# Half of tile 1's expert rows are weighted and summed on VectorE instead of TensorE

### What is the reference?

```python
def block(args):
    xb, idxb, gb = args                      # 128 tokens
    ub = jnp.take(u, idxb, axis=0)
    act = jax.nn.gelu(jnp.einsum('td,thkd->thk', xb, ub), approximate=False)
    vb = jnp.take(v, idxb, axis=0)
    return jnp.einsum('thk,thkd->td', gb * act, vb)
```

### What was edited?

For the slots 128, 130, ... 254 (`ON_DVE`, 64 slots of tile 1) ScalarE no longer builds a diagonal: it makes the Gelu and multiplies it by the gate into one column of `wgts`. VectorE multiplies the `v` half by that column and adds it to `acc` (128x1024), one instruction for each such slot, placed directly behind the dot product of the slot after it. TensorE skips these slots. A buffer that held such a slot is free when its sum is done (`summed`) and not when TensorE is done (`used`). The copy out of `wide` at tile 1's end becomes an addition of `wide` and `acc`. The number of gathers, of dots and of Gelus stays, and so do the order of the slots and the buffers they use.

```diff
+ON_DVE = frozenset(range(128, 256, 2))
+WCOL = 16
...
         def wait_free(engine, g):
 
-            if g < RING:
+            held = [i for i in range(g) if spot(i) == spot(g)]
+            if held and held[-1] in ON_DVE:
+                engine.wait_ge(summed, n_dve(held[-1] + 1))
+            elif held:
+                engine.wait_ge(used, 1 + n_pe(held[-1] + 1))
+            elif g < RING:
                 engine.wait_ge(used, 1)
...
                 elif kind == "gather":
                     _, t, k, n = step
                     for i in range(n):
-                        products(t, k + i)
+                        if t * SLOTS + k + i not in ON_DVE:
+                            products(t, k + i)
...
+            def weight_of(g):
+
+                s, n = spot(g), n_dve(g + 1)
+                t, k = divmod(g, SLOTS)
+                act.wait_ge(gate_done, QH * t + k // (SLOTS // QH) + 1)
+                act.wait_ge(dot, g + 1)
+                af(acts[:, 1, s:s + 1], acts[:, 0, s:s + 1], ACT.Gelu).then_inc(gel, 1)
+                if n > WCOL:
+                    act.wait_ge(summed, n - WCOL)
+                act.wait_ge(gel, g + 1)
+                c = (n - 1) % WCOL
+                af(wgts[:, c:c + 1], acts[:, 1, s:s + 1], ACT.Copy, scale=gate[:, t, k:k + 1]).then_inc(ready, 1)
...
                     for g in range(t * SLOTS + k, t * SLOTS + k + n):
-                        spread_gate(g)
-                        weigh(g)
+                        if g in ON_DVE:
+                            weight_of(g)
+                        else:
+                            spread_gate(g)
+                            weigh(g)
...
                                             acts[:, 0, s:s + 1]).then_inc(dot, 1)
+                    if g - 1 in ON_DVE:
+                        add_up(g - 1)
+
+            def add_up(g):
+
+                n = n_dve(g + 1)
+                c = (n - 1) % WCOL
+                dve.wait_ge(ready, n)
+                v_row = rows_at[spot(g)][:, D:2 * D]
+                if n_dve(g) == n_dve(g // SLOTS * SLOTS):
+                    ve.tensor_scalar(acc[:, :], v_row, wgts[:, c:c + 1], None, ALU.mult).then_inc(summed, 1)
+                else:
+                    dve.wait_ge(summed, n - 1)
+                    ve.scalar_tensor_tensor(out=acc[:, :], in0=v_row, scalar=wgts[:, c:c + 1], in1=acc[:, :],
+                                            op0=ALU.mult, op1=ALU.add).then_inc(summed, 1)
...
-                    ve.tensor_copy(h2[:, t, :], wide[:, :]).then_inc(drained, 1)
+                    last = (t + 1) * SLOTS
+                    dve.wait_ge(used, 1 + n_pe(last))
+                    dve.wait_ge(dot, last)
+                    if n_dve(last) > n_dve(t * SLOTS):
+                        dve.wait_ge(summed, n_dve(last))
+                        ve.tensor_tensor(h2[:, t, :], wide[:, :], acc[:, :], ALU.add).then_inc(drained, 1)
+                    else:
+                        ve.tensor_copy(h2[:, t, :], wide[:, :]).then_inc(drained, 1)
```

More of the change, by code:

```diff
@@ L335, in build @@
         diag = sb("diag", [P, WIDER, P])
+        wgts = sb("wgts", [P, WCOL])
+        acc = sb("acc", [P, D])
         junk = qpT[:, :, :].rearrange("p c t -> p (c t)").bitcast(BF16)
@@ L405, in build @@
         drained, fsq, fdone, out_done = sem("drained"), sem("fsq"), sem("fdone"), sem("out_done")
+        ready, summed = sem("ready"), sem("summed")
         top1_done, lb_diff = sem("top1_done"), sem("lb_diff")
@@ L443, in land_count, with n_pe, n_dve @@
             return 16 * sum(spot(i) == spot(g) for i in range(g + 1))
+        def n_pe(g):
+            return sum(i not in ON_DVE for i in range(g))
+        def n_dve(g):
+            return sum(i in ON_DVE for i in range(g))
         def wait_free(engine, g):
-            if g < RING:
+            held = [i for i in range(g) if spot(i) == spot(g)]
[4 more added lines that the diff above has]
+            elif g < RING:
                 engine.wait_ge(used, 1)
-            elif g < WIDE_FROM:
-                engine.wait_ge(used, 1 + g - RING + 1)
-            elif g < WIDE_FROM + WIDER - RING:
+            else:
                 engine.wait_ge(A_full, n_of("A", ("branch", 1, BRANCH_ORDER[-1], 3, 1, "gate")))
@@ L454, in wait_free @@
                 engine.wait_ge(pv_made, H * HALVES)
[L455 to L458, removed]
         block = ctx.enter_context(nc.Block())
@@ L539, in products @@
                 s = spot(g)
-                pe.wait_ge(dia, g + 1)
+                pe.wait_ge(dia, n_pe(g + 1))
                 for c in range(2):
@@ L762, in spread_gate @@
                 act.wait_ge(gate_done, QH * t + k // (SLOTS // QH) + 1)
-                wait_free(act, g)
+                turned = [i for i in range(g) if spot(i) == spot(g) and i not in ON_DVE]
+                if turned:
+                    act.wait_ge(used, 1 + n_pe(turned[-1] + 1))
                 af(diag[:, spot(g), :], ident, ACT.Copy, scale=gate[:, t, k:k + 1]).then_inc(wgt, 1)
@@ L770, in weigh @@
                 af(acts[:, 1, s:s + 1], acts[:, 0, s:s + 1], ACT.Gelu).then_inc(gel, 1)
-                act.wait_ge(wgt, g + 1)
+                act.wait_ge(wgt, n_pe(g + 1))
                 act.wait_ge(gel, g + 1)
                 af(diag[:, s, :], diag[:, s, :], ACT.Copy, scale=acts[:, 1, s:s + 1]).then_inc(dia, 1)
+            def weight_of(g):
[9 more added lines that the diff above has]
+                af(wgts[:, c:c + 1], acts[:, 1, s:s + 1], ACT.Copy, scale=gate[:, t, k:k + 1]).then_inc(ready, 1)
             for step in steps:
@@ L1229, in _ @@
                     t = step[1]
-                    dve.wait_ge(used, 1 + (t + 1) * SLOTS)
-                    dve.wait_ge(dot, (t + 1) * SLOTS)
-                    ve.tensor_copy(h2[:, t, :], wide[:, :]).then_inc(drained, 1)
+                    last = (t + 1) * SLOTS
[4 more added lines that the diff above has]
+                        ve.tensor_tensor(h2[:, t, :], wide[:, :], acc[:, :], ALU.add).then_inc(drained, 1)
+                    else:
+                        ve.tensor_copy(h2[:, t, :], wide[:, :]).then_inc(drained, 1)
                 elif kind == "last":
```

### What does the profiler show before the change?

One profiled execution on the slowest core, in us unless ns is written; L12 is line 12 of the kernel. 1 busy time (PEld: TensorE's weight loads), 2 busy tenths in 40 slices (PEclk: granted clock), 3 DMA queues, 4 the chain that ended last, 5 costly groups with the idle time before them and its releaser, 6 DMA issues.

```text
span 2030.5 us, 18965 instructions
## 1 busy us (share of the span) xinstructions
PE 1782.9 (88%) x5776; PEld 1063.3 (52%) x5776; DVE 1099.1 (54%) x2941; ACT 815.0 (40%) x2080; POOL 563.7 (28%) x516
## 2 busy tenths in 40 slices
PE   7999898999888889888899999988998779877776
PEld 5558887887545344444466666554554233322222
DVE  2004634113775788864643434467778997544444
ACT  2113225102443444345655554335445444433333
POOL 0000000000333433333333222343444445433331
PEclk8999999999899999998999999999999889999999
DMA  5322222253999999987999999999999999999996
GB/s 210 117 78 86 91 73 94 104 196 125 368 380 366 383 393 400 419 332 281 402 360 355 367 355 402 374 393 406 420 409 377 398 386 405 421 421 421 420 421 287
DMA packets 92949, 644.60 MB, mean 317 GB/s; under 512 B 10288, under 2 KB 11440, under 8 KB 16944
## 3 DMA queue, kind: packets, MB, share of 16 engines
q0 software_dynamic: 73728, 536.90, 65.8%
q1 hardware_dynamic: 18544, 104.39, 13.6%
q10 hardware_dynamic: 576, 2.10, 0.3%
HBM read 641.26 MB, written 2.10 MB: 317 GB/s over the span
## 4 chain that ended last, share of the span: by engine, by line
PE 55%; DMA 18%; DVE 17%; ACT 5%; issue 3%; POOL 0%; DVEq 0%; ACTq 0%; SPq 0%; POOLq 0%
PE bank L533 30%; PE wide L542 21%; DMA arena<-in_uv,arena 18%; DVE arena L987 4%; DVE arena L1173 2%; DVE arena L1170 2%; DVE arena L1192 1%; ACT diag L773 1%; PE wide L641 1%; DVE ys L1177 1%; DVE hT L987 1%; PE bank L555 1%; DVE arena L1215 1%; DVE arena L1217 1%; PE bank L657 1%
## 5 line engine op out<-in xcount | busy, mean ns | idle before, releaser
L542 PE MATMUL wide<-arena,diag 128*128 128x512 f32 x1632 | 781.3, 624 | 150.7 <-ACT diag L773 150.4
L510 POOL DMA_INDIRECT arena<-in_uv,arena x408 | 447.7, 1097 | 1264.9 <-PE wide L542 710.6
L987 DVE CUSTOM_DVE_ANT_0 arena<-arena 128x1024 f32<-128x1024 f32 x408 | 487.9, 1222 | 231.8 <-DMA arena<-in_uv,arena 230.8
L542 PEld LDWEIGHTS wide<-arena,diag 128*128 128x128 f32 x1632 | 310.9, 198 | 566.8 <-issue 301.5
L533 PE MATMUL bank<-hT,W 128*128 128x256 f32 (+2 forms) x1600 | 405.4, 409 | 6.9 <-ACT ys L864 4.5
L533 PEld LDWEIGHTS bank<-hT,W 128*128 128x128 f32 x1600 | 307.1, 193 | 109.4 <-issue 73.8
L770 ACT ACTIVATE acts<-acts 128x1 f32<-128x1 f32 x512 | 102.6, 200 | 584.6 <-DVE acts L987 584.2
L773 ACT ACTIVATE diag<-diag,acts 128x128 f32<-128x128 f32 x512 | 205.7, 402 | 49.0 <-ACT acts L770 2.2
L764 ACT ACTIVATE diag<-cst,arena 128x128 f32<-128x128 f32 x512 | 198.1, 387 | 0.1
L542 PE MATMUL wide<-hT,diag 128*128 128x512 f32 x208 | 105.9, 647 | 27.7 <-ACT diag L773 27.7
L533 PE MATMUL bank<-mx,W 128*128 128x256 f32 x512 | 115.2, 379 | 0.7 <-ACT mx L923 0.7
(11 more groups left out here) (165 smaller groups left out, 1469.2 us busy)
## 6 DMA issues: line engine op xcount, KB each, us to landing
W<-in_w_in SPq DMA_DIRECT2D x52, 1024.0 KB, 4.9
W<-in_w_pq SPq DMA_DIRECT2D x16, 1024.0 KB, 7.2
W<-in_w_br SPq DMA_DIRECT2D x24, 512.0 KB, 5.8
W<-in_w_out SPq DMA_DIRECT2D x8, 1024.0 KB, 8.5
arena<-in_uv,arena POOLq DMA_INDIRECT x408, 9.9
W<-in_w_kv SPq DMA_DIRECT2D x4, 1024.0 KB, 13.4
hT<-in_xT SPq DMA_DIRECT2D x4, 512.0 KB, 9.4
arena<-in_x SPq DMA_DIRECT2D x4, 512.0 KB, 6.8
```

The source lines that it names most:

```text
L510: pool.indirect_dma_start(rows_at[spot(g)], None, a["uv"], bass.IndirectOffsetOnAxis(ap=idx[:, t, k:k + 1], axis=0))\
L542: last = mm(wide[:, 512 * c:512 * c + 512], diag[:, s, :], rows_at[s][:, D + 512 * c:D + 512 * c + 512], start=False, stop=False, skip_gro ...
L987: ve.tensor_tensor_reduce(rows_at[s][:, 0:D], rows_at[s][:, 0:D], h2[:, t, :], 1.0, 0.0, ALU.mult, ALU.add, acts[:, 0, s:s + 1]).then_inc( ...
```

### How fast was the old version?

| | before |
|---|---|
| median of 3 runs | 2032.81 us (2032.6 to 2034.97) |
| profiled execution, its own time | 2032.27 us |
| its span | 2030.5 us |
| TensorE matmul busy | 1782.9 us (88%) |
| VectorE busy | 1099.1 us (54%) |
| ScalarE busy | 815.0 us (40%) |
| GpSimd busy | 563.7 us (28%) |
| moved by DMA | 644.60 MB, of it 536.90 MB by the indirect gathers |

### Faster or slower?

The kernel now needs 1.8% less time.

| | before | after |
|---|---|---|
| median | 2032.7 us (2027.02 to 2034.97, 4 runs) | 1995.89 us (1994.87 to 1996.57, 4 runs) |
| ratio to before, 95% interval | | 0.9824 [0.9806, 0.9841] |
| span of the profiled execution | 2030.5 us | 1993.6 us |
| TensorE matmul busy | 1782.9 us | 1696.8 us |
| VectorE busy | 1099.1 us | 1176.5 us |

The kernel is 1.8% faster. The gather and weight traffic is the same (644.60 and 644.57 MB), so the question is where 37 us went.

What follows compares the result with a forecast made beforehand. TensorE alone was taken to bound the branch projections, then DMA at 400 GB/s. Gains of 20 us there, 6 us attention, 1 us output projection and 2 us rest sum to 29 us: 2004 us, between 1990 and 2019 us.

Steps and rivals of the forecast that it cites:

- the removed work does not come back whole: Branch projections: TensorE loses about 29 slots or 50 us, but gathers are next in line, so the gain is 20 us.
- the ceiling of 400 GB/s: Gather rate taken as the DMA limit in tile 1, from its fullest stretch with 403 GB/s at a share of 1.00.
- 6 us from the attention part: Attention, 901 to 1026 us: floor 107 us for about 43 MB; 6 us of the possible 18 counted as gain.
- 3 us from the rest of tile 1: After the branch projections: output projection gains 1 us, already at 403 GB/s; the rest of tile 1 perhaps 2 us.
- Later tiles should only start sooner: Tiles after tile 1: unchanged in themselves, only starting sooner; no gain of their own counted.
- The rival of a slower kernel: Tile 1: VectorE waits for ScalarE's weight, 64 sums cost 1.29 us each, DMA-bound stretches return nothing; some 2045 us; slower: chance 0.04.
- the branch term: Branch projections, 1026 to 1250 us: about 81 MB at 400 GB/s takes 203 us, a gain of 20 us.

### Why was the prediction right, and where it was off?

**The main cause.** In the branch projections TensorE alone set the time: it was busy for all of 215 us at full granted clock. The change takes 29 slots of 1.72 us, 50 us, from it there. The stretch fell from 215.3 to 180.7 us, 34.6 of the 36.9 us between the two spans. With TensorE's work put back as products of zeros, and everything else as in the changed kernel, the stretch was again 215.3 us and the kernel 2034.5 us. With only these 29 slots moved the kernel took 0.986 of the time before [0.9837, 0.9884]; with only the other 35 moved, 0.9978 [0.9967, 0.9988].

**Right: the removed work does not come back whole, as DMA is next.** The prediction said that gathers would take over before TensorE's 50 us were won. They did: the DMA share rose from 0.93 to 1.01, the rate was 401 GB/s or more in every slice of 4 us between 1040 and 1200 us, where it had dipped to 205, and gathers of 14 to 15 us entered the chain. When TensorE was given still less to do there (busy 156 us instead of 172 us), the stretch stayed at 182.1 us, at 419 GB/s.

**Mis-sized: the ceiling of 400 GB/s.** The prediction took it from the fullest stretch of tile 1, the output projection with 403 GB/s at a share of 1.00, and so counted 20 us for the branch projections (81 MB at 400 GB/s are 203 us of its 224 us, 21 us less to be exact). They gave 34.6 us, because the gathers ran at 412 to 419 GB/s. In that output projection TensorE was busy for 55.00 of 55 us, so its 403 GB/s was the pace at which TensorE freed buffers and no limit of the DMA: with half of the slots taken from TensorE, the same six buffers carried 420 GB/s there. The ceiling stood elsewhere in the profile before. Of its 40 slices, that from 812 to 863 us moved 419 GB/s with six buffers, and those from 1726 to 1979 us moved 420 and 421 GB/s with ten. By 420 GB/s the term comes out near. The kernel before moved about 78 MB in these 215 us (in MB per us, 0.360 x 108.4 + 0.363 x 107.0); at 420 GB/s that takes 185 us, a gain of 30 us. The rest lies in transfers that no longer fall into the stretch: the kernel after moves about 75 MB in it (0.412 x 91.9 + 0.419 x 89.0). The Trainium skill, in "Perfetto Trace Analysis", section "Roofline", puts the practical ceiling of a single active core of this chip at about 120% of 358 GB/s, an estimate of 430 GB/s. By that estimate the 78 MB would take 181 us; the 419 to 421 GB/s of this case's fullest stretches stay somewhat below it.

**Wrong: 6 us from the attention part.** The prediction took what the transfers need at 400 GB/s as the floor there, 18 us under the measured length, and counted 6 of these 18 us, as waits and longer sums would keep some holes open. The part gave 0.9 us, which is within the scatter: two kernels with the same work there took 130.5 and 131.7 us. Neither engine's load sets the length. It was 131.4 us before, 132.0 us with TensorE's load kept and the sums added, 130.5 us with the change, and 129.7 us with the sums cut to 16 columns. In its place, argued from the waits and not shown by a run of its own, stand in-order hand-overs through ScalarE. In one group of the kernel after, the table load of 1.28 us for the gate's function, that for the square root and that for Gelu follow each other, VectorE waits 6.02 us for the weight and TensorE 3.79 us for the diagonal behind it.

**Wrong: 3 us from the rest of tile 1.** The prediction gave the output projection 1 us and what follows in the tile 2 us. Together, from the last gate product to tile 1's copy, they took 109.6 us instead of 106.1 us. VectorE's first product with `g_ffn` behind the output projection, in the norm, splits this into two parts:

| kernel | output projection | behind it, to tile 1's copy |
|---|---|---|
| before | 58.5 us | 47.6 us |
| only the 29 slots in the branch projections moved | 60.0 us | 45.9 us |
| only the other 35 moved | 55.1 us | 51.3 us |
| the change | 58.3 us | 51.3 us |
| the change, TensorE's work kept as products of zeros | 58.5 us | 51.5 us |
| the change, TensorE relieved further in the branch projections | 57.5 us | 50.2 us |
| the change, the attention part's sums made short | 57.4 us | 50.5 us |

The output projection gave 0.2 us, near the 1 us predicted. The part behind it, with the norm and the start of the top-k, took 50.2 to 51.5 us in all five kernels that sum its slots on VectorE and 45.9 and 47.6 us in the two that don't. So the change lost about 4 us there where 2 us of gain were counted, and TensorE's relief made no difference (51.3 and 51.5 us). The windows of this part, in the order before, only the 29 slots, the change, products of zeros (us, then busy time and instructions of TensorE, its weight loads, VectorE, ScalarE and GpSimd, then the granted clock, DMA share and GB/s):

```profile
1305.40:1353.00 47.60, 39.66 (x120) 21.12 (x120) 31.02 (x84) 22.48 (x64) 20.41 (x19) 0.96 0.92 363
1276.60:1322.50 45.90, 38.01 (x120) 20.57 (x120) 31.00 (x84) 22.48 (x64) 20.99 (x18) 1.00 0.97 378
1267.10:1318.40 51.30, 31.74 (x88) 17.21 (x88) 40.26 (x91) 19.63 (x56) 21.26 (x18) 0.77 0.94 368
1304.90:1356.40 51.50, 41.42 (x120) 21.75 (x120) 40.46 (x91) 19.29 (x56) 23.33 (x18) 0.93 0.87 333
```

VectorE's busy time rose from 31 to 40 us, and the sums lie in the chain of waits of the changed kernel there, among VectorE's own norm and top-k work:

```profile
1285.69 1.28 DVE acc L1031
...
1289.27 1.20 DVE acc L1031
...
1292.75 1.20 DVE acc L1031
...
1302.72 1.20 DVE acc L1031
```

Moving the slots outside the branch projections alone was worth 0.2%, 2 to 7 us, where the prediction's terms outside add up to 9 us. "Later tiles should only start sooner" held: 668.9 and 666.6 us from tile 1's copy to tile 3's.

**The rival of a slower kernel.** It had each of 64 sums cost its full 1.29 us because VectorE waits for ScalarE inside each group, and gave some 2045 us, a time whose working it did not give: 64 sums of 1.29 us are 83 us, and 12 us more than before were forecast. The wait exists, 41.6 us over the tile, of it 14.9 us in the branch projections. But VectorE was busy there for only 81 of 215 us before, and 117 of 181 us after, so sums and waits found room. In the attention part they found room too. Only behind the output projection, where top-k work queues on VectorE, did the rival's mechanism show, with the 4 us above.

In all, 29 us were predicted and the spans differ by 36.9 us: the branch term was 15 us too small and the attention term 5 us too large, and the small ones were 6 us worse than counted (3.5 us lost instead of 3 us won), while 4.9 us lie ahead of tile 1 and behind it, where no cause is claimed. That the time came out so near is in part luck, as errors of opposite sign met: with the branch term at its measured size and the others as counted, the sum would have been 44 us and the forecast 1989 us.

### What carries over to other kernels?

Work moved off an engine pays only in stretches where that engine is busy without a gap, and up to the point where the next resource is full. Here 29 slots inside such a stretch gave most of the gain (1.4%), and 35 outside it 0.2%. Where the engine that takes over the work is itself in the chain, the move costs time: some 4 us behind the output projection here. A ceiling for the next resource is safely taken only from a stretch in which that resource is what others wait for: here a DMA share of 1.00 beside a TensorE that was busy for 55 of 55 us stood at 403 GB/s, and 420 GB/s came through once TensorE was relieved. And a stretch need not be set by the load of any one engine: in the attention part, making TensorE or VectorE lighter moved only the waits.

### What did the runs show of the hardware?

The granted clock of TensorE fell with its load in the attention part, and the stretch's length did not follow it. The same window in the kernel before and then in the kernel after (us, then busy time and instructions of TensorE, its weight loads, VectorE, ScalarE and GpSimd, then the granted clock, DMA share and GB/s):

```profile
900.00:1031.00 131.00, 112.44 (x344) 65.02 (x344) 66.29 (x113) 75.26 (x181) 42.84 (x39) 0.96 0.89 343
```

```profile
900.00:1031.00 131.00, 92.59 (x277) 56.39 (x276) 89.02 (x134) 68.23 (x160) 47.47 (x40) 0.86 0.92 355
```

With 67 matmul instructions fewer in it, TensorE saw 0.86 of its clock instead of 0.96. At one place it did nothing for 4.99 us, waiting for a diagonal, and the four slot instructions behind it took 3.78 us at a granted clock of 0.50, the lower of its two levels (1.2 GHz), where they take 1.72 us at 1.00 (2.4 GHz). With products of zeros in place of the removed work the mean was 0.96 again. The stretch was 130.5 us at 0.86 and 132.0 us at 0.96. So TensorE's busy time fell by less than its work, 20 us where 67 instructions of 0.43 us are 29 us, and the lower clock did not lengthen the stretch.

The DMA share in the windows saturates less sharply than the rate. Shares of 1.00 and 1.01 stood beside 403 GB/s before and 412, 415, 419 and 421 GB/s after. The rate, beside what TensorE does in the same stretch, said more about the room that was left.
